# Spreading the next head's projection over attention steps: a balance of two engines, or the number of query columns

## The diff under test

Until now, the quanta of a step were set from modelled costs: a step gets what TensorE needs to be longer by one common `level` than the exponentials of the step after it. Now the 160 quanta are dealt out in proportion to the step's query columns, at a rate taken over all steps but the last four, so that the count is reached about there. The rounding, the cut at a unit's end and the total are unchanged.

```diff
     steps = head_steps(HEADS[p])
     if p + 1 == NH:
         return [0] * len(steps)
-    pe = [0.67 * (s[4] - s[3]) / 512 for s in steps]
-    act = [sum(0.18 + 0.00167 * (b - a) for a, b, _ in segments(HEADS[p], s)) for s in steps]
-    want = [act[min(n + 1, len(steps) - 1)] - pe[n] for n in range(len(steps))]
-    low, high = 0.0, 60.0
-    for _ in range(60):
-        level = (low + high) / 2
-        if sum(max(0.0, (level + x) / 0.216) for x in want) < NQUANTA:
-            low = level
-        else:
-            high = level
+    per_column = NQUANTA / sum(s[4] - s[3] for s in steps[:-4])
     done, owed, out = 0, 0.0, []
-    for x in want:
-        owed += max(0.0, (high + x) / 0.216)
+    for s in steps:
+        owed += per_column * (s[4] - s[3])
         n = min(int(owed + 0.5), 8 - done % 8)
         done = min(NQUANTA, done + n)
         owed -= n
```

## The computation

```python
h = rms_norm(x, norm_g[l])
proj = jnp.einsum('bsd,dc->bsc', h, w_in[l])
q, k, v, z_a, u, vb, z_b, g_a, g_b = jnp.split(proj, split_idx, axis=-1)
...
    s = jnp.einsum('bqhmd,bkhmd->bhmqk', qi, k) * scale
    s = s - slopes[None, :, None, None, None] * dist_i
    s = jnp.where(causal, s, NEG_INF)
    p = jax.nn.softmax(s, axis=-1)
    a = p[:, :, 0] - lam * p[:, :, 1]
    return jnp.einsum('bhqk,bkhe->bqhe', a.astype(v.dtype), v)
```

## The kernel as it stood

| | before |
|---|---|
| time, median of 3 | 1347.58 us (1346.91 to 1348.31) |
| the profiled execution | 1348.22 us, span of the slowest core 1347.1 us |
| TensorE busy | 1223.0 us, 91% |
| ScalarE busy | 733.7 us, 54% |
| VectorE busy | 564.3 us, 42% |
| exponentials (L756) | 850 instructions, 520.1 us |
| granted TensorE clock, mean | 0.973 |

### One profiled run, no edit

How to read it: one execution, slowest core, us unless ns; L and a number is a source line. 1 busy time by engine, 2 the same in 40 slices (tenths; PEclk the granted TensorE clock), 3 DMA queues, 4 the chain that set the end, 5 groups by cost and what they waited for, 6 DMA issues and landing times.

```text
span 1347.1 us, 27386 instructions; the slowest of 8 cores (1341.0 to 1347.1 us)
## 1 busy us (share of the span) xinstructions
PE 1223.0 (91%) x9768; PEld 683.3 (51%) x9886; DVE 564.3 (42%) x1041; ACT 733.7 (54%) x1285; POOL 131.3 (10%) x184
## 2 busy tenths in 40 slices
PE   1687999999999999899888978999999999999997
PEld 1454566566566556456464543444555444444443
DVE  3583223323323421433435456940347522233367
ACT  4575777777777777778665576333333211111143
POOL 0001001002001001101011141001000001101000
PEclk9898999999999999999999976999999999999999
DMA  9843000003000000300000072223326204174024
GB/s 212 253 143 48 2 2 2 2 2 48 2 1 2 1 1 8 43 1 2 1 2 1 1 92 35 32 32 44 50 68 124 48 0 63 45 144 63 1 79 172
DMA packets 64194, 63.06 MB, mean 47 GB/s; under 512 B 2880, under 2 KB 53440, under 8 KB 64064
## 3 DMA queue, kind: packets, MB, share of 16 engines
q0 software_dynamic: 49920, 25.17, 14.8%
q1 hardware_dynamic: 14144, 36.13, 8.3%
HBM read 78.07 MB, written 8.39 MB: 64 GB/s over the span
## 4 chain that ended last, share of the span: by engine, by line
PE 79%; ACT 8%; issue 5%; DMA 4%; DVE 3%; POOL 1%; ACTq 0%; DVEq 0%; POOLq 0%
PE psall L624 29%; PE psall L558 12%; PE psall L519 11%; PE psall L525 9%; PE psall L542 8%; ACT sb_P L756 7%; PE psall L635 4%; PE psall L686 4%; DMA sb_wV<-w_in 4%; POOL sb_P L475 1%; DVE sb_KT L861 1%; PE psall L651 1%; PE psall L661 1%; PE psall L491 1%; DVE sb_fo L871 0%
## 5 line engine op out<-in xcount | busy, mean ns | idle before, releaser
L756 ACT ACTIVATE sb_P<-psall,sb_bias 128x256 bf16<-128x256 f32 (+4 forms) x850 | 520.1, 662 | 196.7 <-PE psall L542 192.8
L558 PE MATMUL psall<-sb_V,sb_P 128*128 128x130 bf16 x3192 | 279.2, 223 | 50.3 <-ACT sb_P L756 30.9
L624 PE MATMUL psall<-sb_hT_own,sb_wh 128*128 128x512 bf16 x1252 | 292.3, 379 | 1.5
L558 PEld LDWEIGHTS psall<-sb_V,sb_P 128*128 128x128 bf16 x3192 | 207.3, 98 | 133.1 <-issue 94.8
L624 PEld LDWEIGHTS psall<-sb_hT_own,sb_wh 128*128 128x128 bf16 x1280 | 123.3, 98 | 139.9
L542 PE MATMUL psall<-sb_QT,sb_KT 64*128 64x512 bf16 (+3 forms) x1060 | 181.8, 341 | 2.8 <-issue 1.3
L783 ACT ACTIVATE sb_tA<-psall 128x512 bf16<-128x512 f32 x96 | 57.3, 597 | 219.4 <-PE psall L624 219.3
L475 POOL TENSOR_TENSOR sb_P<-sb_P,sb_trim 128x256 bf16<-128x256 bf16 x128 | 88.0, 688 | 617.6 <-ACT sb_P L756 617.6
L864 DVE CAST sb_V<-psall 128x512 bf16<-128x512 f32 x58 | 40.1, 692 | 163.0 <-PE psall L525 163.0
L542 PEld LDWEIGHTS psall<-sb_QT,sb_KT 64*128 64x128 bf16 x1060 | 50.8, 93 | 88.3 <-issue 46.9
L861 DVE CAST sb_KT<-psall 128x512 bf16<-128x512 f32 x62 | 42.8, 690 | 113.1 <-PE psall L519 96.6
(11 more groups left out here) (119 smaller groups left out, 1009.6 us busy)
## 6 DMA issues: line engine op xcount, KB each, us to landing
sb_xt<-x SPq DMA_DIRECT2D x32, 512.0 KB, 14.9
sb_wh<-w_in POOLq DMA_DIRECT2D x24, 512.0 KB, 11.4
sb_o_n<-x SPq DMA_DIRECT2D x8, 512.0 KB, 10.3
sb_YA<-x SPq DMA_DIRECT2D x8, 512.0 KB, 11.0
out<-sb_o_n SPq DMA_DIRECT2D x16, 256.0 KB, 2.1
out<-sb_YA SPq DMA_DIRECT2D x16, 256.0 KB, 2.2
sb_wK<-w_in POOLq DMA_DIRECT2D x4, 512.0 KB, 6.9
sb_wQ<-w_in POOLq DMA_DIRECT2D x4, 512.0 KB, 9.5
```

The lines of the kernel that those rows point to most:

```text
L558: mm = e.matmul(reg, lhsT=P[n % NP][:, m, i * 128:(i + 1) * 128], rhs=V[p % 2][:, NOWN * which + j, :], start=first, stop=False, skip_grou ...
L624: mm = e.matmul(bank(b), lhsT=wt[:, dc, c4 * 128:(c4 + 1) * 128], rhs=srcT[:, dc, tg * 512:(tg + 1) * 512], start=(dc == 0), stop=(dc == 7))
L756: ex = e.activation(out=P[n % NP][:, :, a:b], in_=S[:, :, a:b], func=AF.Exp, scale=0.125, bias=bias[:, col:col + 1])
```

## Measured

New time over old: 1.0061, so slower.

The changed kernel took 1357.71 us (median of 5 executions), the kernel before 1348.31 us beside it. The ratio is 1.0061, with a 95% interval of 1.0047 to 1.0074: slower by about 0.6%. Medians in this document are over all executions, and ratios leave out those in which one die ran at a lower clock, as one of these five did, at 1481 us.

A forecast was written before the change was run, and what follows sets the result against it. The prediction took attention to be bound by TensorE, with ScalarE close behind. Losses of 7 us at heads' ends and 5 us at column groups' inner ends, less about 3 us back, gave 1356 us, between 1348 and 1364.

The forecast's parts named there:

- What bounds the stage: Attention: TensorE bounds, ScalarE close behind; a wide head's full step takes TensorE 1.32 us against 1.11 us of exponential.
- The end of a head, 7 us for seven heads: Heads' last four steps and next head's first: TensorE waits, displaced quanta lengthen full steps; 0.9 to 1.2 us a head.
- The inner ends of column groups, 5 us: Column groups' ends inside heads: about three quanta fewer cost another 0.4 us in each of some twelve, 5 us.
- 3 us back from unit ends and earlier evictions: Unit ends and head change: larger quanta shorten some 0.32 us waits, evictions are done earlier; about 3 us back.
- The way to the other side: Unit ends: fuller steps remove most waits, half of 18.9 us goes, tail hidden, 1342 us; chance of faster 0.12.
- The narrow heads gain little: Narrow heads: little gain, as their exponentials are in proportion to columns; no size given.

## Afterwards

### Why the prediction was right

The forecast was 1356 us, between 1348 and 1364, and slower; 1357.71 us was measured, ratio 1.0061.

**The main cause.** The change takes the rate over all steps but a head's last four, so those steps get almost none of the next head's projection work, which is dealt out in quanta (one matmul of 512 columns or four of 128), and in a wide head no quantum at all, and it goes to steps where TensorE is the limit. With nothing else changed against the old rule, emptying these four steps took 1358.3 us against 1350.0 us (ratio 1.0059), which is the whole loss. With the proportional rule kept and the four steps counted in, the kernel took 1346.1 us (ratio 0.9965, under 1). A wide head's end (from the first causal mask that GpSimd applies in its last column group to the first of the next head) has a floor, whatever stands beside it. Behind the third head it takes 8.25 us with 12 quanta, 8.38 us with 8 and 8.12 us with none. Quanta moved into the full steps, which were already longer than their exponential (1.31 against 1.11 us), cost their whole length: leaving out eight steps instead of none put 12 quanta of the second head elsewhere and made it at least 107.56 us long instead of 104.58 us, 0.25 us for each. A quantum's own time on TensorE is 0.23 us (three of them from 321.69 to 322.37 us in the trace of before).

Against the old rule this price explains only a part. There the last eight steps of a wide head held 13 quanta and took 9.55 us; with the four steps emptied they hold 8, and the head's end is 1.0 to 1.3 us shorter. Yet the second, third and fourth heads are 0.8 to 1.6 us longer, under either rule. So the five quanta cost 1.8 to 2.8 us elsewhere, about twice 0.25 us each. What the rest is, the order in which the quanta fall onto the steps or something else, was not isolated. The two rules also lose in different heads: the changed kernel mostly in the four wide ones, the old rule with emptied ends mostly in the narrow fifth and seventh (2.9 and 4.1 us for the mean core).

**What bounds the stage** was read rightly: TensorE in full steps, with ScalarE idle for 0.20 us in each, before and after.

**The end of a head, 7 us for seven heads** by the forecast, is the mechanism that was right and a term that was too small. With only these steps emptied under the old rule, it is 8 us; between the two proportional kernels, which differ only in whether the four steps count, it is 11.6 us by the medians (1357.7 less 1346.1) and 13 us by their ratios to the kernel before (1.0061 and 0.9965). The forecast took 0.9 to 1.2 us a head; between the two proportional kernels the shortest passages of the second, third and fourth heads, on cores without a clock fall, differ by 1.3 to 1.6 us. Left out besides was TensorE's clock. Its falls went from 6 to 18 over the eight cores in the profiled executions (12 with the four steps counted in), and six of the added ones lie directly behind the second and the third head. The shortest and longest passage of the fourth head, with the same instructions, differ by 1.5 us, so twelve more falls are about 2 us for the mean core (an estimate: 12 times 1.4 us over 8), of the 7.1 us by which the mean core's attention grew. The time is that of the slowest core, which had four falls.

**The inner ends of column groups, 5 us** by the forecast, was the wrong term. The proportional rule with all steps counted in gives these narrow steps just as few quanta, and is faster than the balance. Single groups did get longer (the third group's diagonal 7.2 us from its first mask to its last instead of 6.7 us), but with the four steps counted in that stretch took 6.4 us: how the units of eight fall onto the steps decides there, and not the rule.

**3 us back from unit ends and earlier evictions** (eight quanta make a unit, which VectorE then evicts) can't be seen in the changed kernel: TensorE's waits for exponentials from 130 to 640 us were 18.9 us in 56 times before and 18.8 us in 54 after. But with the proportional rule and the four steps counted in they were 16.0 us in 42 times, and that kernel was 3.9 us faster than before. So a gain of about the forecast size is there, and the emptied ends hide it. That it comes from the unit ends and the evictions, as forecast, was not isolated. The way to the other side needed half of these waits gone, and about a sixth went. Its 1342 us does not follow from its own numbers either: half of 18.9 us off 1347.6 us is 1338 us.

The sum came out well in part by luck: the 5 us too many for the inner ends stood in for what the heads' ends cost beyond the 7 us.

**The narrow heads gain little** was right in sum: with the changed rule in them alone the kernel took 1352.2 us, ratio 1.0005 with an interval across 1, and the mean core's attention was 1.6 us longer. So the loss, which the forecast spread over seven heads, lies mostly in the four wide ones. Inside that, in the changed kernel, the sixth head's shortest passage was 0.8 us shorter, and the seventh and eighth together 2.6 us longer, of which about 1.4 us is a clock fall in the seventh that three cores escaped before and none after. Why the rest of those two heads is longer was not isolated.

### What to carry to other kernels

Filler work for a busy engine should lie where that engine waits on a chain that can't be shortened. Here the narrow last steps of a head were such a place, and keeping them free moved the work to where it cost its full length. Before choosing between two rules of distribution, look at how they treat the last steps: here an elaborate balance and a plain proportion were within 0.4% of each other, and the exclusion of four steps was worth 0.6 to 1.0%. A mark that occurs at fixed places (here the masks on an otherwise idle engine) times each stretch on every core, where the clock held, to 0.1 us or better, and shows what a comparison of whole times hides.

### What the runs showed of the hardware

At the change from the third to the fourth head of the changed kernel, TensorE was busy for 1.5 and then 1.1 of 2 us on all eight cores, with the same instructions; behind it the granted clock fell from 2.4 to 1.2 GHz on five cores and stayed up on three. At the change from the second to the third head, with the same 1.5 and 1.1 us, it fell on one. In the kernel before and in the proportional one with all steps counted in, TensorE was busy for 2.0 and then 1.4 or 1.5 us at these two places, and it fell on none. A busy share like that of the changed kernel does not always bring a fall: with the old rule and an emptied end it was 1.6 and 1.1 us at both places, and the clock fell at one of the sixteen. One fall cost 1.4 to 1.5 us in the fourth head. Over the eight cores, in one profiled execution each, there were 6 falls in the attention in the kernel before, 12 in the proportional one with all steps counted in, 18 in the changed one, 21 with the old rule and an emptied end, and 42 with eight steps left out. The count alone does not give the time: the second of these kernels is the fastest.

The Trainium skill, "TensorE: Matmul & The Clock Gate", section "What's actually happening", says that the clock is gated by how busy the engine has been recently; the traces agree, in that the three kernels with emptied ends in every head have 18 to 42 falls and the two with none 6 and 12. It also says that the monitoring runs freely and does not start anew with a kernel, so that a change of clock comes at varying places from run to run; that would fit cores that do the same work and differ, and no run here isolates it.
